# A depthwise convolution on TensorE: two neighbouring positions of 16 channels per group of 32 output columns

## The diff under test

A group of 32 output columns now holds 16 channels at two neighbouring positions (even and odd, `f`) instead of 32 channels at one. The rows of a product hold the 16 channels with eight offsets: four shifts of the even positions and four of the odd. One product therefore moves 256 columns where it moved 512; `m` runs over the two halves of the block's eight groups, and there are four steps where there were eight. `ub` is written with even and odd positions apart, the filter's input `U` is brought by 16 DMAs of 64 partitions, ScalarE writes the filtered values into `cvm` and `cvs`, and eight DMAs a block put them in `cb`, with the even positions of each group of 512 ahead of the odd. The square for the statistics is taken in the next block's turn, once these have landed; VectorE puts positions back in order at the `pw` product. Weights, bias and identity are laid out to match.

```diff
-MIX = [GATING[0], GATING[1], GATING[2], ("s0", 14), GATING[3], GATING[4], GATING[5], ("taps",), GATING[6], GATING[7],
-       ("s0", 15), GATING[8], GATING[9], ("fin", 0), GATING[10], GATING[11]]
+MIX = [GATING[0], ("sq0", 14), GATING[1], GATING[2], ("s0", 14), GATING[3], ("taps",), GATING[4], GATING[5], GATING[6],
+       GATING[7], ("sq0", 15), GATING[8], GATING[9], ("s0", 15), GATING[10], ("fin", 0), GATING[11]]
...
-            for k in range(8):
-                for j in range(4):
-                    lhsT = dg[cc % 2][:, j * 8 + k, :]
-                    if g < 2:
-                        c0 = 2 + g * 512 + 4 * k
-                        ins = e.matmul(bk[32 * j:32 * j + 32, :], lhsT=lhsT, rhs=u4[cc % 2][:, j, c0:c0 + 512],
-                                       start=(k == 0), stop=(k == 7))
...
+            for m in range(2):
+                for s in range(4):
+                    for j in range(4):
+                        lhsT = dg[cc % 2][:, (m * 4 + j) * 4 + s, :]
+                        if g < 2:
+                            c0 = 1 + g * 256 + 4 * s
+                            ins = e.matmul(bk[32 * j:32 * j + 32, m * 256:(m + 1) * 256], lhsT=lhsT,
+                                           rhs=U[cc % 2][:, m * 4 + j, c0:c0 + 256], start=(s == 0), stop=(s == 3))
...
     def act_taps(e, cc):
         for g in range(3):
-            c0, n = TG[g]
             key = ("conv", cc, g)
             e.wait_ge(*mm.at(key))
-            e.activation(out=cb[:, cc, c0:c0 + n], in_=pbank[B.of[key]][:, 0:n], func=AF.Identity,
-                         bias=vecT[:, cc:cc + 1]).then_inc(rda.sem, 1)
-        e.wait_ge(*rda.at(("conv", cc, 0)))
+            if g == 0:
+                if cc >= 2:
+                    e.wait_ge(*ld_cb[cc % 2].at(cc - 2))
...
+            for m in range(2):
+                dst = cvm[cc % 2][:, g, m, :] if g < 2 else cvs[cc % 2][:, m, :]
+                ins = e.activation(out=dst, in_=bk[:, m * w:(m + 1) * w], func=AF.Identity,
+                                   bias=bdwT[:, 2 * cc + m:2 * cc + m + 1])
+                if m:
+                    ins.then_inc(rda.sem, 1)
+
+    def act_sq0(e, cc):
+        e.wait_ge(*ld_cb[cc % 2].at(cc))
         if cc >= 2:
             e.wait_ge(*mm.at(("s0", cc - 2)))
         e.activation(out=sqc[cc % 2], in_=cb[:, cc, 0:512], func=AF.Square).then_inc(sq_ok.sem, 1)
...
+            if cc >= 2:
+                act_sq0(e, cc - 2)
             if cc:
                 act_taps(e, cc - 1)
...
+        def conv_out(cc):
+            e.wait_ge(*rda.at(("conv", cc, 2)))
+            for m in range(2):
+                for f in range(2):
+                    e.dma_start(out=cb[64 * m:64 * m + 64, cc, 0:1024].rearrange("p (g f t) -> p g f t", g=2, f=2)[:, :, f, :],
+                                in_=cvm[cc % 2][f::2, :, m, :]).then_inc(ld_cb[cc % 2].sem, 16)
+                    e.dma_start(out=cb[64 * m:64 * m + 64, cc, 1024 + 32 * f:1056 + 32 * f],
+                                in_=cvs[cc % 2][f::2, m, :]).then_inc(ld_cb[cc % 2].sem, 16)
...
-            for j in range(4):
-                for r in range(4):
-                    e.dma_start(out=u4[cc % 2][32 * r:32 * r + 32, j, :],
-                                in_=ub[cc % 2][32 * j:32 * j + 32, r:r + 1600]).then_inc(ld_u4[cc % 2].sem, 16)
+            for j in range(8):
+                for f in range(2):
+                    s = ub[cc % 2][16 * j:16 * j + 16, f, :]
+                    shifted = bass.AP(s.tensor, s.offset, [list(s.ap[0]), [1, 4], [1, 800]])
+                    e.dma_start(out=U[cc % 2][64 * f:64 * f + 64, j, :], in_=shifted).then_inc(ld_u4[cc % 2].sem, 16)
             if cc < 14:
                 hist(cc + 2)
+            if cc:
+                conv_out(cc - 1)
             e.dma_start(out=sc_s[cc, 0:26, :], in_=sc_in[cc, 4:30, :]).then_inc(st_old.sem, 16)
+        conv_out(15)
```

More of the change, by code:

```diff
@@ L18 @@
     0, 128, 256, 384, 512, 576, 640, 704, 720, 736, 738)
-K_ID32 = 866
-K_PART = 898
-CW = 902
+K_ID16 = 866
+K_PART = 882
+CW = 886
 TG = ((0, 512), (512, 512), (1024, 64))
@@ L204, in build_program @@
     w_o_gla = din("w_o_gla", [D, D])
-    wdw_t = din("wdw_t", [128, 16, 4, 8])
-    vec_t = din("vec_t", [128, 52])
+    wdw_t = din("wdw_t", [128, 16, 64])
+    vec_t = din("vec_t", [128, 36])
+    bdw_t = din("bdw_t", [128, 32])
     walr_t = din("walr_t", [128, 256])
@@ L266, in build_program @@
     eps_t, one_t = eps_one[:, 0:1], eps_one[:, 1:2]
-    vecT = at("vecT", AC + 10816, (52,), F32)
-    wdwT = at("wdwT", AC + 11040, (16, 4, 8), F32)
+    vecT = at("vecT", AC + 10816, (36,), F32)
+    wdwT = at("wdwT", AC + 11040, (16, 64), BF16)
+    bdwT = at("bdwT", AC + 10656, (32,), F32)
     hp_tail = at("hp_tail", AC + 13088, (16, 32), BF16)
     ident_f = cst[:, K_ID:K_ID + 128]
-    id32 = cst[:, K_ID32:K_ID32 + 32]
+    id16 = cst[:, K_ID16:K_ID16 + 16]
     mask = cst[:, K_MASK:K_MASK + 128]
@@ L349, in build_program @@
     cb = at("cb", R3, (16, NT), BF16)
-    u4 = [at("u4_%d" % i, R2 + i * 12800, (4, 1600), BF16) for i in range(2)]
-    ub = several("ub", R2 + 25600, 2, (1604,), BF16)
+    U = [at("U%d" % i, R2 + i * 12800, (8, 800), BF16) for i in range(2)]
+    ub = several("ub", R2 + 25600, 2, (2, 804), BF16)
     sg = [at("sg0", R2 + 32064, (512,), F32), at("sg1", R5 + 16384, (512,), F32)]
@@ L356, in build_program @@
     dg = several("dg", AC + 14112, 2, (32, 32), BF16)
+    cvm = several("cvm", AC + 4128, 2, (2, 2, 256), BF16)
+    cvs = several("cvs", R2 + 34496, 2, (2, 32), BF16)
     sct = several("sct", AC + 18208, 2, (4, 128), F32)
@@ L438, in build_program @@
     ub_z = Tally(nc, "s_dve_pad_zero")
+    ld_cb = [Tally(nc, "s_ld_cb%d" % i, 16) for i in range(2)]
+    ld_bdw = Tally(nc, "s_ld_bdw", 16)
+    ld_tw = Tally(nc, "s_ld_tap_weights", 16)
     ld_sct = [Tally(nc, "s_ld_sct%d" % i, 16) for i in range(2)]
@@ L695, in build_program @@
         ring(("sb_", cc), rda)
+        if cc >= 2:
+            sq_ok.plan((0, cc - 2))
         if cc:
@@ L698, in build_program @@
                 ring(("conv", cc - 1, g), rda)
-            sq_ok.plan((0, cc - 1))
         ring(("ut", cc), rda)
@@ L708, in build_program @@
                 ring(("conv", 15, g), rda, 4)
-            sq_ok.plan((0, 15))
+        elif u[0] == "sq0":
+            sq_ok.plan((0, u[1]))
         elif u[0] in ("s0", "st"):
@@ L772, in build_program @@
     ld_c.plan("all")
-    for k in range(3):
+    for k in range(2):
         ld_c2.plan("all")
+    ld_bdw.plan("all")
+    ld_tw.plan("all")
     ld_walr.plan("all")
@@ L873, in build_program @@
             ld_u4[cc % 2].plan(cc)
+        for _ in range(8):
+            ld_cb[cc % 2].plan(cc)
         ld_sct[cc % 2].plan(cc)
@@ L1276, in pe_taps @@
             bk = pbank[B.of[key]]
-            for k in range(8):
-                for j in range(4):
-                    lhsT = dg[cc % 2][:, j * 8 + k, :]
-                    if g < 2:
-                        c0 = 2 + g * 512 + 4 * k
-                        ins = e.matmul(bk[32 * j:32 * j + 32, :], lhsT=lhsT, rhs=u4[cc % 2][:, j, c0:c0 + 512],
-                                       start=(k == 0), stop=(k == 7))
[L1284 to L1287, removed]
+            for m in range(2):
[6 more added lines that the diff above has]
+                                           rhs=U[cc % 2][:, m * 4 + j, c0:c0 + 256], start=(s == 0), stop=(s == 3))
+                        else:
+                            rhs = U[cc % 2][:, m * 4 + j, 528:800].rearrange("p (s t) -> p s t", t=17)[:, :, 4 * s:4 * s + 2]
+                            ins = e.matmul(bk[32 * j:32 * j + 32, m * 32:(m + 1) * 32].rearrange("p (s t) -> p s t", t=2),
+                                           lhsT=lhsT, rhs=rhs, start=(s == 0), stop=(s == 3))
             ins.then_inc(mm.sem, 1)
@@ L1743, in act_taps @@
         for g in range(3):
-            c0, n = TG[g]
             key = ("conv", cc, g)
             e.wait_ge(*mm.at(key))
-            e.activation(out=cb[:, cc, c0:c0 + n], in_=pbank[B.of[key]][:, 0:n], func=AF.Identity,
-                         bias=vecT[:, cc:cc + 1]).then_inc(rda.sem, 1)
-        e.wait_ge(*rda.at(("conv", cc, 0)))
+            if g == 0:
+                if cc >= 2:
+                    e.wait_ge(*ld_cb[cc % 2].at(cc - 2))
+                elif cc == 0:
+                    e.wait_ge(*ld_bdw.end())
+            w = 256 if g < 2 else 32
+            bk = pbank[B.of[key]]
+            for m in range(2):
[6 more added lines that the diff above has]
+        e.wait_ge(*ld_cb[cc % 2].at(cc))
         if cc >= 2:
@@ L1784, in act_mix @@
                 act_taps(e, 15)
+            elif u[0] == "sq0":
+                act_sq0(e, u[1])
             elif u[0] == "sqr":
@@ L1793, in act_mix @@
                     if (t, cc) == (1, 0):
-                        e.wait_ge(*rda.at(("conv", 15, 2)))
+                        e.wait_ge(*ld_cb[1].end())
```

(65 more changed lines are left out.)

## The program it belongs to

```python
u = glu_a * jax.nn.sigmoid(glu_b)
u_ext = jnp.concatenate([s_conv.astype(u.dtype), u], axis=1)
c = lax.conv_general_dilated(u_ext, w_dw[:, None, :].astype(u.dtype), window_strides=(1,),
                             padding='VALID', dimension_numbers=('NWC', 'WIO', 'NWC'),
                             feature_group_count=CONV_CHANNELS) + b_dw
c = layernorm(c, g_ln, b_ln)
y_b = jax.nn.silu(c) @ w_pw2
s_conv_new = u_ext[:, -(CONV_WIDTH - 1):]
mixed = jax.nn.sigmoid(gate_a) * y_a + jax.nn.sigmoid(gate_b) * y_b
```

## Baseline

| what | before |
|---|---|
| time, median of 3 (lowest to highest) | 2654.89 us (2651.4 to 3135.23) |
| profiled execution, span of the slowest core | 2650.2 us |
| cores | 2642.6 to 2650.2 us |
| PE / PEld / DVE / ACT / POOL busy | 96% / 49% / 41% / 25% / 9% |
| granted TensorE clock, mean of the cores | 0.992 to 0.994 |
| convolution blocks, 985 to 1320 us: PE busy | 333.49 of 335 us |
| same stretch: DVE / ACT busy | 66.59 / 63.68 us |
| filter products start on the chain of waits (512 columns) | 1026.13, 1046.85, 1067.48 us |
| DMA issues `u<-ub` | 256 of 100 KB |
| DMA share of time, 1008 to 1028 / 1028 to 1048 us | 1.14 / 0.56 |

### Its profile

How to read it: one execution, slowest core, us unless ns; L and a number is a source line. 1 busy time by engine, 2 the same in 40 slices (tenths; PEclk the granted TensorE clock), 3 DMA queues, 4 the chain that set the end, 5 groups by cost and what they waited for, 6 DMA issues and landing times.

```text
span 2650.2 us, 46044 instructions; the slowest of 8 cores (2642.6 to 2650.2 us)
## 1 busy us (share of the span) xinstructions
PE 2556.7 (96%) x17276; PEld 1287.7 (49%) x17276; DVE 1098.8 (41%) x1798; ACT 651.5 (25%) x1262; POOL 246.6 (9%) x260
## 2 busy tenths in 40 slices
PE   5899999999989999999999999999999999999998
PEld 2445555555544445555544444544444444444443
DVE  5544174746431012122143431554627364453726
ACT  4553153433621001112177000501010101001013
POOL 1000133333220000000000000000000000000000
PEclk9999999999999999999999999999999999999999
DMA  9297389787865567887744764666445553545443
GB/s 220 57 203 123 70 197 197 195 196 191 183 174 78 82 79 148 166 154 137 163 64 84 140 127 64 88 103 86 67 65 69 84 71 64 70 75 79 64 64 135
DMA packets 225946, 309.91 MB, mean 117 GB/s; under 512 B 9796, under 2 KB 169284, under 8 KB 220964
## 3 DMA queue, kind: packets, MB, share of 16 engines
q0 software_dynamic: 161808, 163.65, 44.5%
q1 hardware_dynamic: 63923, 143.32, 17.8%
HBM read 399.03 MB, written 48.74 MB: 169 GB/s over the span
## 4 chain that ended last, share of the span: by engine, by line
PE 90%; ACT 3%; DVE 2%; DMA 2%; issue 2%; SPq 0%; DVEq 0%; ACTq 0%; POOL 0%; POOLq 0%
PE bank L903 69%; PE bank L1113 3%; PE tbank L1113 2%; PE tbank L1101 2%; PE bank L1101 2%; PE bank L1282 2%; PE bank L1080 2%; PE tbank L1080 2%; PE bank L1379 1%; DMA m_x<-x_main 1%; PE bankOS L903 1%; DMA p_x<-x_pre 1%; PE bank L1315 1%; PE bank L1313 0%; DMA S0z<-sg_in 0%
## 5 line engine op out<-in xcount | busy, mean ns | idle before, releaser
L903 PE MATMUL bank<-hfT,wslot 128*128 128x512 bf16 (+1 forms) x3072 | 473.8, 317 | 0.0
L903 PE MATMUL bank<-hT,wslot 128*128 128x512 bf16 (+1 forms) x2368 | 434.2, 345 | 0.0
L903 PE MATMUL bank<-wslot,fT 128*128 128x512 bf16 x1920 | 422.0, 379 | 0.0
L2411 DVE TENSOR_TENSOR x<-bank,x 128x512 f32<-128x512 f32 x480 | 330.3, 691 | 92.4 <-DVE x L2411 51.1
L903 PEld LDWEIGHTS bank<-hfT,wslot 128*128 128x128 bf16 x3072 | 230.5, 98 | 243.9 <-issue 2.9
L903 PEld LDWEIGHTS bank<-hT,wslot 128*128 128x128 bf16 x2368 | 201.9, 98 | 224.7 <-issue 2.8
L903 PEld LDWEIGHTS bank<-wslot,fT 128*128 128x128 bf16 x1920 | 186.6, 98 | 226.2 <-issue 3.3
L1863 ACT ACTIVATE xs<-bank 128x512 f32<-128x512 f32 (+1 forms) x192 | 84.2, 471 | 797.4 <-PE bank L903 796.2
L2399 DVE SCALAR_TENSOR_TENSOR fT<-bank,xs 128x512 bf16<-128x512 f32 (+1 forms) x192 | 97.0, 532 | 373.6 <-ACT xs L1863 373.5
L2522 POOL DMA_DIRECT2D wslot<-w_in x74 | 71.4, 968 | 790.4 <-PE bank L1315 305.1
L903 PE MATMUL bank<-oT,wslot 128*128 128x512 bf16 (+1 forms) x768 | 119.9, 317 | 2.5 <-DVE oT L2165 2.5
(11 more groups left out here) (294 smaller groups left out, 2828.3 us busy)
## 6 DMA issues: line engine op xcount, KB each, us to landing
wslot<-w_ff POOLq DMA_DIRECT2D x31, 2048.0 KB, 19.8
wslot<-w_in POOLq DMA_DIRECT2D x14, 2048.0 KB, 22.0
u<-ub SPq DMA_DIRECT2D x256, 100.0 KB, 4.8
wslot<-w_in POOLq DMA_DIRECT2D x44, 512.0 KB, 9.9
wslot<-w_in POOLq DMA_DIRECT2D x18, 1024.0 KB, 18.8
S0p<-sg_in SPq DMA_DIRECT2D x32, 512.0 KB, 5.5
sg_s<-S0p SPq DMA_DIRECT2D x32, 512.0 KB, 5.6
S0q<-sg_in SPq DMA_DIRECT2D x24, 512.0 KB, 5.7
```

The source lines that it names most:

```text
L903: ins = e.matmul(out, lhsT=l, rhs=r, start=(i == 0), stop=(i == n - 1))
L2411: e.tensor_tensor(out=x1[tb][:, cg * 512:(cg + 1) * 512], in0=pbank[B.of[key]], in1=x1[tb][:, cg * 512:(cg + 1) * 512], op=ALU.add).then_i ...
```

## On the chip

Run time went up by 1.1%.

| what | before | after |
|---|---|---|
| time, median (runs) | 2654.38 us (4) | 2687.48 us (4) |
| ratio, with 95% interval | 1 | 1.0113 [1.0088, 1.0139] |
| profiled execution, span of the slowest core | 2650.2 us | 2678.3 us |
| granted TensorE clock, mean of the cores | 0.992 to 0.994 | 0.984 to 0.989 |
| PE / ACT busy | 96% / 25% | 95% / 25% |

The kernel became slower by 1.1%, some 30 us. The ratio compares undisturbed executions only, and so is smaller than that of the two medians. The slowest core after is another one (core 1) than before (core 7).

A forecast was written before the change was run, and what follows sets the result against it. Result landing, not TensorE, was to bound convolution: two blocks 18.2 + 21.7 + 0.6 = 40.5 us, gaining about 6 us; some 10 us waiting at the end made +4 us. Predicted 2657 us, range 2630 to 2690.

The forecast's parts named there:

- Saving of the filter: Convolution stage on TensorE: halved columns take 64 long products from 3.48 to 1.74 us a block, 28 us over 16 blocks.
- Order of events: Convolution stage: results land behind the next input's DMAs, then ScalarE squares, and the statistics product two blocks later waits in TensorE's order.
- the size of that loop: Two convolution blocks: 18.2 us to next ready input, 21.7 to landing, 0.6 for the square: 40.5 us, 20.2 each.
- The landing: Filter results by eight DMAs behind sixteen input DMAs: landed about 21.5 to 22 us after the block's input is ready.
- The sum: Whole kernel: 6 us gained over the convolution blocks against some 10 us of waiting at the stage's end, +4 us.
- The wait at the end: End of convolution stage: block 14's square comes about 20 us after block 15's input, TensorE waits some 10 us.
- The other side: Results land within 19 us of the ready input, TensorE stays the limit: 28 us less a few, 2634 us.
- Packets: DMA engines in the convolution stage: extra small packets named as a further risk, without a size.

## Review

### Why the prediction was right in its direction and its range, and too low by 30 us

The forecast was 2657 us, barely slower, with 2630 to 2690 us as range; measured were 2687 us.

**Main cause.** The filtered values no longer go straight from ScalarE into the tile that is squared, but through eight DMAs behind the sixteen of the next block's input, and land 22.7 us after that input is ready; the square waits for them, and the statistics product, in TensorE's fixed order, for the square. In this way TensorE stood still for 36.1 us in eight waits (other waits grew by 2.1 us), and some 16.6 us more went to work at the lower clock; the shorter filter gave back 27.2 us, which leaves 27.6 us. What shows it: with nothing changed but squares and statistics wanted one block later, the kernel took 2642.7 us, 0.5% less than before the change; and with the detour alone put into the kernel before, that kernel became 0.7% slower (2674.3 us).

**Saving of the filter: right.** 1.74 us a block were forecast, since the pace of the long products is set by their columns; 3.89 became 2.19 us, 1.70 us less.

**Order of events: right.** The forecast was a loop over two blocks: statistics product, next ready input, landing, square. That loop is in the chain of waits as described.

**The step that failed is the size of that loop.** "From that product to the next ready input are some 18.2 us", true of the kernel before (17.8 us from 1050.90 us, 18.4 us from 1030.28 us, though the rows named for it end at 1056 us), measured 20.9 us (1033.73 to 1054.59 us). The forecast put TensorE into waiting and left its speed as it was. After the wait of 4.75 us the granted clock was 0.50, and the 64 projections took 15.43 instead of 13.98 us, the statistics and the history ahead of them 1.66 instead of 0.87 us. The landing was forecast at 21.7 us and took 22.7 us. Together with the square: 20.9 + 22.7 + 0.9 = 44.5 us for these two blocks, not 40.5 us. Over twelve blocks (1052.48 to 1312.62 us) a block took 21.7 us, more than before, where 20.2 us were forecast. The sum came to +4 us (2659 us, by which 2657 us is a little low), the profiled execution to +28 us; the 16.6 us of slow clock, for which the sum had no term, are the largest part of the difference.

"TensorE: Matmul & The Clock Gate", section "What's actually happening", of the Trainium skill says that the throttled state is the default and that activity releases it. The trace agrees: 0.50 after standing still, 1.00 again under products.

**The wait at the end: nearly right.** Some 10 us were forecast. It was 12.3 us, and the sixteen projections after it took 4.75 us, where at the upper clock they take 13.98 / 4 = 3.5 us.

**The other side.** 2634 us were named for the case that the results land in time. They were never reached: with the results issued by ScalarE the kernel took 2652 us, with the squares moved 2643 us. What limits then is the input of the filter, for which TensorE waited 12.6 and 7.2 us. Before the change the same sixteen issues had a block of 20.63 us; with the short filter a block is 18.9 us, and they just don't fit in the blocks that share the DMA engines with the weight load. The forecast had looked for the second limit among the results only.

**Packets.** They were named as a further risk. Hardly any weight load beside the same packets gave 2649.8 us, and the input split over two issuing engines 2656.8 us with results still 20.7 us late: what makes the chain long is both its 24 issues and the load on the DMA engines. The smaller packets did not make it longer where the weights are loaded: with the detour alone in the kernel before, whose input has packets of 3200 B, the square there started 22.3 to 23.9 us after the first input issue, and with packets of 1600 B 21.5 to 24.4 us.

### What to carry to other kernels

When a result leaves its engine by a detour, follow it to its first reader, and compare the whole time to landing with the time until that reader stands in the order of the engine that is the limit; the cheapest cure is often a later place for the reader (here 42 us for a change of three numbers and an order). When a limit engine starts to wait for several microseconds at a time, reckon its work after the wait at the lower clock too. And a stage made shorter also shortens the time that every prefetch in it has: look at the slack of each before counting the gain, in the blocks in which another load runs.

### What the runs showed of the hardware that was not expected

Short waits and long ones are not of one price. With the detour alone, six waits of 0.2 to 1.7 us cost only themselves (the 64 projections after them kept 13.98 us); with the short filter added, a wait of 4.75 us was followed by 15.43 us for the same work.

A second issuing engine made the first one somewhat slower: over the blocks sixteen issues of SyncE took 11.6 to 12.0 us in the changed kernel (the medians of its eight cores), and 12.3 to 13.0 us with the results' eight DMAs issued by ScalarE.
